# Three rotating places for weights and two kept gate pieces, in place of four and one, beside a ring of fourteen row slots

**Profiler page.** One profiled execution on the slowest core, in us unless ns is written; L12 is line 12 of the kernel. 1 busy time (PEld: TensorE's weight loads), 2 busy tenths in 40 slices (PEclk: granted clock), 3 DMA queues, 4 the chain that ended last, 5 costly groups with the idle time before them and its releaser, 6 DMA issues.

```text
span 1810.9 us, 11185 instructions
## 1 busy us (share of the span) xinstructions
PE 1112.8 (61%) x2803; PEld 500.3 (28%) x2803; DVE 1445.3 (80%) x2804; ACT 249.5 (14%) x566; POOL 974.9 (54%) x1028
## 2 busy tenths in 40 slices
PE   8988873735767785662777866665668830005554
PEld 4444431322322332331332332233333210001111
DVE  1133999998879975788978992899889999997777
ACT  1230120111011101112011110211202100001010
POOL 0000536665547753555546772655546777777773
PEclk9989996867889898785899989887779975556787
DMA  9986999999999999999999999999999999999996
GB/s 332 347 269 189 342 403 366 406 407 409 401 408 410 409 403 402 409 406 408 406 404 399 400 386 404 408 408 405 408 404 391 388 410 409 409 410 410 409 410 280
DMA packets 220787, 700.98 MB, mean 387 GB/s; under 512 B 19777, under 2 KB 34321, under 8 KB 220723
## 3 DMA queue, kind: packets, MB, share of 16 engines
q0 software_dynamic: 147456, 536.94, 75.0%
q1 hardware_dynamic: 73267, 163.33, 24.6%
HBM read 698.87 MB, written 1.32 MB: 387 GB/s over the span
## 4 chain that ended last, share of the span: by engine, by line
DMA 38%; DVE 34%; PE 15%; issue 6%; POOL 5%; ACT 2%; SPq 0%; DVEq 0%; ACTq 0%
DMA rows<-peer_v,index 17%; DMA rows<-peer_u,index 15%; DVE acc L779 11%; DVE rows L769 11%; PE proj L1264 10%; DMA weights<-w_in 7%; POOL rows L557 5%; PE proj L1251 1%; DVE gates L1162 1%; DVE gates L1163 1%; DVE gates L1160 1%; DVE topi L1107 1%; PE proj L1243 1%; PE psT L1461 1%; DVE topi L1114 1%
## 5 line engine op out<-in xcount | busy, mean ns | idle before, releaser
L557 POOL DMA_INDIRECT rows<-peer_u,index x512 | 488.0, 953 | 527.7 <-DVE rows L769 265.6
L769 DVE SCALAR_TENSOR_TENSOR rows<-rows,acc 128x1024 f32<-128x1024 f32 x512 | 605.3, 1216 | 52.8 <-DMA rows<-peer_u,index 47.0
L557 POOL DMA_INDIRECT rows<-peer_v,index x512 | 486.7, 951 | 284.1 <-DVE acc L779 146.4
L779 DVE SCALAR_TENSOR_TENSOR acc<-rows,coef,acc 128x1024 f32<-128x1024 f32 x343 | 441.1, 1286 | 94.8 <-DMA rows<-peer_v,index 72.3
L1264 PE MATMUL proj<-weights,hT 128*128 128x512 f32 (+2 forms) x904 | 448.4, 651 | 68.7 <-DMA weights<-w_in 55.8
L1461 PE MATMUL psT<-rows,attention 128*128 128x512 f32 x322 | 198.6, 701 | 309.3 <-ACT attention L578 170.1
L1264 PEld LDWEIGHTS proj<-weights,hT 128*128 128x128 f32 x904 | 190.2, 218 | 298.8 <-issue 201.7
L1461 PE MATMUL psO<-rows,attention 128*128 128x512 f32 x322 | 183.9, 656 | 0.0
L1461 PEld LDWEIGHTS psT<-rows,attention 128*128 128x128 f32 x322 | 54.1, 204 | 447.8 <-DMA rows<-peer_v,index 270.9
L578 ACT ACTIVATE attention<-ident,coef 128x128 f32<-128x128 f32 x161 | 61.6, 399 | 340.4 <-PE psO L1461 336.0
L1394 PE MATMUL psT<-ident,attention 128*128 128x128 f32 x96 | 24.0, 358 | 127.2 <-DVE recip L1012 51.3
(11 more groups left out here) (167 smaller groups left out, 854.5 us busy)
## 6 DMA issues: line engine op xcount, KB each, us to landing
weights<-w_in SPq DMA_DIRECT2D x59, 1024.0 KB, 17.1
weights<-w_pq SPq DMA_DIRECT2D x15, 1024.0 KB, 15.8
weights<-w_in SPq DMA_DIRECT2D x18, 768.0 KB, 16.0
weights<-w_out SPq DMA_DIRECT2D x13, 1024.0 KB, 15.1
rows<-w_in SPq DMA_DIRECT2D x11, 1024.0 KB, 14.3
rows<-peer_u,index POOLq DMA_INDIRECT x512, 14.1
rows<-peer_v,index POOLq DMA_INDIRECT x512, 14.2
weights<-w_a SPq DMA_DIRECT2D x8, 768.0 KB, 9.9
```

The lines of the kernel that those rows point to most:

```text
L557: pool.indirect_dma_start(rows[:, slot, :], None, (peer_u, peer_v)[phase], bass.IndirectOffsetOnAxis(ap=index[:, s % 2, k:k + 1], axis=0))\
L769: V.scalar_tensor_tensor(out=rows[:, slot, :], in0=rows[:, slot, :], scalar=1.0, in1=acc[:, :], op0=ALU.mult, op1=ALU.mult, accum_out=acts ...
L779: V.scalar_tensor_tensor(out=after, in0=rows[:, slot, :], scalar=coef[:, k:k + 1], in1=before, op0=ALU.mult, op1=ALU.add).then_inc(rows_us ...
```

**Timings so far.**

| what | value |
|---|---|
| time, median of 3 runs | 1815.55 us (1813.76 to 1816.88) |
| the profiled execution: its time, its span | 1812.7 us, 1810.9 us |
| moved by DMA | 700.98 MB, mean 387 GB/s |
| busy share: PE, DVE, POOL, ACT | 61%, 80%, 54%, 14% |
| gathers (queue 0), other loads (queue 1), share of 16 engines | 75.0%, 24.6% |
| chain that ended last: DMA, DVE, PE | 38%, 34%, 15% |

**Computes.**

```python
for l in range(DEPTH):                                  # DEPTH = 2
    h = rmsnorm(x, g_mix[l])
    proj = h @ w_in[l]                                  # q/k/v of A and B, C's low-rank parts, 3 x 1024 gate logits
    a_qkv, b_q, b_k, b_v, c_q, c_kv, c_kr, gates = split_in_proj(proj)
    ...                                                 # three attentions: y_a, y_b, y_c
    g = jax.nn.sigmoid(gates.reshape(bsz, seq, 3, d))
    mix = (g[:, :, 0] * (y_a @ w_branch_a[l]) + g[:, :, 1] * (y_b @ w_branch_b[l])
           + g[:, :, 2] * (y_c @ w_branch_c[l]))
    x = x + mix @ w_out[l]
    h2 = rmsnorm(x, g_ffn[l])
    x = x + peer_ffn(h2, w_peer_q[l], peer_sub_keys[l], peer_u[l], peer_v[l])
return rmsnorm(x, g_final)

def peer_ffn(h, w_q, sub_keys, u, v_e):
    ...                                                 # 16 of 16384 experts for each of 8 heads: idx, gate
    act = jax.nn.gelu(jnp.einsum('tkd,td->tk', u[ic], xc), approximate=False)
    return jnp.einsum('tk,tkd->td', gc * act, v_e[ic])
```

**Change tried.** The second half of gate chunk 0 is kept as well as the first, and the places that rotate fall from four to three, so the number of places stays five. The second tile of each layer loads one piece of 1 MB less, 2 MB in all. While both halves are held (from gate chunk 0 of a layer's first tile to gate chunk 0 of its second), three places outside the ring take all other pieces, where four did.

```diff
-KEPT = ((("gate", 0), 0),)
-W_SLOTS = 4 + len(KEPT)
+KEPT = ((("gate", 0), 0), (("gate", 0), 1))
+W_SLOTS = 3 + len(KEPT)
 W_EXTRA = RING // 2
```

**After the run.** The edit cost 0.59% of the run time.

The changed kernel takes 1826.29 us (median of 4 runs, 1825.1 to 1827.76); the kernel before takes 1814.65 us beside it. The ratio is 1.0059 with a 95% interval of 1.0046 to 1.0072: 11.6 us slower.

What follows compares the result with a forecast made beforehand. The prediction took the kernel as bound by data from the first gathers on, with DMA at 403 GB/s and VectorE 98% busy. It summed 1815.5 - 5.2 + 12 + 3 = 1825 us, between 1814 and 1838.

Steps and rivals of the forecast that it cites:

- The fifth gather goes out 19 us later.: Stage 0's fifth gather, issued at 191.8 us before, waits for av's second piece until 210.8 us; later gathers follow 19 us later.
- Its row lands 7 us after its issue, VectorE stands 16 us.: Fifth row, needed by VectorE at 201.8 us, lands about 7 us after issue, near 218 us; VectorE stands some 16 us.
- 4.5 to 5 MB of transfers are lost, 12 us, and not won back.: During the 19 us delay the DMA loses 4.5 to 5 MB of 7.2 MB, 12 us at 403 GB/s, never won back.
- The 2 MB saved give back 5.2 us.: Two 1 MB pieces fewer to load, at 403 GB/s, give back 2 x 2.6 = 5.2 us.
- Three places cost 3 us in all, as mostly the ring covers them.: Pieces are asked for one piece later with three places, not four; the ring mostly covers this, so 3 us.
- The route by which the time might have fallen to 1810 us: Early weights use free DMA, TensorE runs ahead, VectorE slack absorbs late rows: 1810 us; over 0.2% faster given chance 0.12.

**Why the prediction was right, and which of its terms were not.**

The main cause. Giving one of the rotating places away moved the second piece of av (the value weights of the first attention) of stage 1 into the ring pair that the fifth gather fills. That gather then waited until TensorE had used the piece: it went out at 210.2 us in place of 191.8 us, and all later ones stand behind it. VectorE stood 13.4 us for its row, while TensorE's products in the same stretch were only about 1.6 us late, and the DMA moved 3.5 MB in place of 7.2 MB between 191 and 211 us. With only this wait added to the kernel before, it took 14.6 us more (1829.47 against 1814.88 us); with the change made in layer 0 only, 13.4 us more; with it made in layer 1 only, where no gathers start anew, 2.5 us less (1812.43 against 1814.93 us). The whole change cost 11.6 us (1826.29 against 1814.65 us).

Point by point, as the prediction had it:

- *The fifth gather goes out 19 us later.* Right: 18.4 us.
- *Its row lands 7 us after its issue, VectorE stands 16 us.* The step was a little off: the row landed and the dot began 4.2 us after the issue, and VectorE stood 13.4 us. The 7 us were an estimate from the first gather (185.2 us) and its dot (194.5 us), which are 9.3 us apart; VectorE was busy with other work right up to that dot, so they do not show a landing. In the kernel with the wait alone it was 6.7 us, and VectorE stood 16.4 us.
- *4.5 to 5 MB of transfers are lost, 12 us, and not won back.* The mechanism is right. The window up to 211 us lost 3.7 MB and the next one (211 to 226 us, at 360 in place of 407 GB/s) another 0.7 MB, together 4.4 MB or 10.9 us at 403 GB/s. Not won back: ScalarE's sigmoid of stage 1 was 12.6 us late, that of stage 3 still 11.4 us. Priced at the end, by the kernel with this wait alone, the term is 14.6 us, not 12.
- *The 2 MB saved give back 5.2 us.* This term was mis-sized. With the two pieces cut from 1 MB to 64 KB and nothing else changed, the kernel took 1.8 us less (ratio 0.9991, 0.9982 to 1.0000). In layer 1 keeping the piece was worth 2.5 us for 1 MB (ratio 0.9986, 0.9977 to 0.9995), and 1 MB is 2.6 us at 403 GB/s; in the kernel before, VectorE was busy only 13.5 of the 40 us ahead of that piece's use (1100 to 1140 us), with the DMA at 399 to 405 GB/s. In layer 0, TensorE used the piece at 261 us, and from 260 to 280 us VectorE was busy 19.45 of 20 us whether the DMA moved 394 GB/s (before) or 317 (pieces cut). The likely reading, argued and not shown, is that the layer 0 piece counts little, as VectorE sets the pace there. The intervals of the two runs overlap, and no run cut the layer 0 piece by itself.
- *Three places cost 3 us in all, as mostly the ring covers them.* Mis-sized as one general term, and the reason holds only up to the first gathers, since the ring is not lent afterwards. In layer 1 three places cost nothing that shows (2.5 us less with them, nearly the whole 2.6 us of the piece). At the start of the gathers a missing place can cost nearly the whole loss. With the gather put back on time by lending the ring one pair less, the kernel took 1822.2 us, still 7.3 us above the kernel before: av's second piece was asked for late, TensorE stood 4.9 us for it and then ran at a granted clock of 0.50 for some 6 us, chunk bqk (the query and key weights of the second attention) was done 9.9 us late, and VectorE stood 9.5 us for a square root that ScalarE computes behind it. With one of four places left idle, two ring pairs less lent and nothing saved, it took 12.4 us more, and VectorE stood 13.3 us for the same root. In the changed kernel itself this cost did not arise: av's second piece lay in the ring, bqk was done 1.5 us late, and VectorE did not wait for the root.

So the mechanism was right, and the closeness of the total, 1825 against 1826.3 us, is in part luck: the wait was sized 2.6 us too low (12 for 14.6), the saving 3.4 us too high (5.2 for 1.8), and the 3 us for three places, which did not show, made up for about half of these two. The measured terms, 14.6 less 1.8, give 12.8 us where the whole change cost 11.6; that is within the scatter of the runs. The route by which the time might have fallen to 1810 us, catching up where VectorE has slack, did not come about: ScalarE's sigmoids of the later stages stayed 11.4 to 11.7 us late.

Left open is what keeping both pieces would give with the gather on time and a fourth place beside them; no run had all three. And the small difference between 14.6 us (wait alone) and 13.4 us (the change in layer 0, which has 1 MB less to load) was not taken apart.

**What to carry to other kernels.**

When a buffer is lent to a second use, look at the last borrower in each slot, and at who waits for it: a change of one place can put a later piece in front of an in-order queue, and here one such wait cost 11 to 15 us, while the transfers that the change saves were worth 2. Price saved bytes by the stretch they lie in: 1 MB was worth 2.5 us in layer 1, while 2 MB cut from both layers were worth 1.8 us (their intervals overlap, so how the worth splits is not shown). Where two streams share the DMA, undoing one late start can uncover the other stream's shortage: putting the gather back on time at the price of a place for weights gave back only about 4 of 11.6 us.

**What the runs showed that was not expected.**

A gather with no other gather ahead of it was there quickly, though the DMA was busy with weights (389 GB/s from 210 to 212 us): the first dot began 4.2 us after the issue of its gather, while over the whole kernel the median from issue to landing is 15.3 us.

The second surprise is how little came back when the late gather was put on time by giving up a ring pair: the 13.4 us wait for a row went, and a 9.5 us wait for a root came in its place.

The third is that a late weight piece was paid for twice. After TensorE had stood 4.9 us for it, the granted clock read 0.50 for the next 6 us, and the eight matmuls with the piece took 5.49 us in place of 2.74.
